# Transposed inputs, selection by pairs of token blocks, and memory attention between channel pieces in a transformer layer

### What does this kernel compute?

```python
proj = x @ w_in                       # 1024 -> 256+128+64+8 token columns, 1024 channel columns
c_q, c_kv, k_idx, idx_w, g_b, g_c, h_conv, q_mem = split(proj)
c_q, c_kv = rms_norm(c_q), rms_norm(c_kv)
# sparse attention, by blocks of 128 queries
q_lat = (c_q @ w_uq) @ w_uk * 64 ** -0.5          # 8 heads
dots  = (c_q @ w_qidx) . k_idx                    # 8 index heads
score = sum_h relu(dots_h) * idx_w_h              # causal
sel   = top_k(score, 128)
y_a   = softmax(q_lat . c_kv[sel] + bias) @ c_kv[sel] @ w_uv
y_b   = g_b * causal_conv3(g_c * h_conv)
y_c   = softmax(q_mem . (mem @ w_mem_k) / 8) @ (mem @ w_mem_v)
x     = layer_norm(ALPHA * x + concat(y_a, y_b, y_c) @ w_out)
ffn   = routed_experts(x) + shared_expert(x)      # top 8 of 64 experts
out   = layer_norm(ALPHA * x + ffn)
```

### What does the change do?

The host gives x and mem transposed, w_uk transposed, conv_w by channel, and w_in cut into token columns and eight channel pieces. The transposes of x, mem and w_uk on TensorE and their evictions are gone; x itself is loaded a second time, in one transfer late in the attention, for the residual. Token blocks 0 and 1 go through normalisation, latents and index queries ahead of blocks 2 and 3. Blocks are scored in the order 1, 2, 3; each of the sixteen rounds of block 1 stands after one head's sum of blocks 2 and 3, and the rounds of blocks 2 and 3 follow. The four memory projections stand between the dots. The latent queries (`ql`) come ahead of all channel pieces and are evicted by ScalarE alone; the first three units' logits, the memory logits and the memory transposes stand between the channel pieces. The maxima and the exponentials of memory attention read PSUM directly. ScalarE rounds the channel weights during the last dots and `qT`. w_out is loaded in two halves, later than before, and the bias table earlier.

```diff
-QBS = (3, 2, 1)
+QBS = (1, 2, 3)
+PIECES = (("qm", 0), ("qm", 1), ("gc", 0), ("hc", 0), ("gb", 0), ("gc", 1), ("hc", 1), ("gb", 1))
 FILLS_S = (
...
+    [("cT", 0), ("cT", 1), ("qiT", 0, 0), ("qiT", 0, 1)] + [("dot", 1, h) for h in range(NI)]
+    + [("cT", 2), ("cT", 3), ("qiT", 1, 0), ("qiT", 1, 1)]
+    + [("kmT", 0)] + [("dot", 2, h) for h in range(4)] + [("kmT", 1)] + [("dot", 2, h) for h in range(4, 8)]
+    + [("vm", 0)] + [("dot", 3, h) for h in range(4)] + [("vm", 1)] + [("dot", 3, h) for h in range(4, 8)]
+    + [("qT", m) for m in range(4)] + [("ql", h) for h in range(H)]
+    + [("qm", 0), ("qm", 1), ("ml", 0, 0), ("ml", 0, 1), ("gc", 0), ("ml", 1, 0), ("ml", 1, 1), ("hc", 0)]
+    + [("ml", 2, 0), ("ml", 2, 1), ("gb", 0), ("ml", 3, 0), ("ml", 3, 1), ("gc", 1)]
+    + [("pmT", 0, m) for m in range(MB)] + [("hc", 1)] + [("pmT", 1, m) for m in range(MB)] + [("gb", 1)]
+    + [("pmT", b, m) for b in (2, 3) for m in range(MB)] + [("yc", j) for j in range(2)]
...
 # SyncE
+        sp.dma_start(xT[:, 0, :, :], a["xT"][0]).then_inc(loaded["xT0"], 16)
+        for k in range(0, DK, 4):
+            sp.dma_start(w_tok[:, k:k + 4, :], w_rows(a["w_tok"])[:, k:k + 4, :]).then_inc(loaded["w_tok"], 16)
...
+        wo = a["w_out"][0].rearrange("(k p) n -> p k n", p=P)
+        sp.wait_ge(s_filled, NO_S["yc", 1] + 1)
+        sp.dma_start(w_out[:, 4:8, :], wo[:, 4:8, :]).then_inc(loaded["w_out_high"], 16)
...
+        sp.wait_ge(v_filled, NO_V[("lg", *UNITS[-1], 3)] + 1)
+        sp.dma_start(w_out[:, 0:4, :], wo[:, 0:4, :]).then_inc(loaded["w_out_low"], 16)
+        emptied_v(sp, ("lg", *UNITS[-1], 3))
+        sp.dma_start(X[:, :, :], a["x"][0].rearrange("(b p) d -> p b d", p=P)).then_inc(loaded["x"], 16)
 # GpSimd
+        for i in range(8):
+            pool.wait_ge(chan_his, i + 1)
+            pool.tensor_tensor(w_chan_lo[:, i, :, :], w_chan[:, i, :, :], chan_hi[:, i, :, :], ALU.subtract).then_inc(chan_los, 1)
 # ScalarE
         def mem_exps(b):
+            act.wait_ge(mem_maxed, 3 * (b + 1))
+            for j in range(2):
+                bk = full_s(act, ("ml", b, j))
+                for i in range(2):
+                    n = 2 * j + i
+                    act.activation(lm[b][:, n, :], bk[:, i * M:(i + 1) * M], ACT.Exp, bias=mmax[:, b, n:n + 1],
+                                   accum_out=msum[:, b, n:n + 1]).then_inc(s_emptied if i else mem_exp, 1)
...
+        att_exps(0)
+        mem_exps(0)
+        empty(("gc", 0), gcT[:, 0, :])
+        mem_exps(1)
+        act.wait_ge(bias_stored, 16)
+        empty(("hc", 0), u[:, 0, 2:])
+        mem_exps(2)
+        empty(("gb", 0), gbT[:, 0, :])
+        mem_exps(3)
+        empty(("gc", 1), gcT[:, 1, :])
+        memory_probs(0)
+        att_exps(1)
+        empty(("hc", 1), u[:, 1, 2:])
...
 # VectorE
+        for h in range(NI):
+            score(1, h)
+        causal_scores(1)
+        for n in range(2 * NI):
+            score(2 + n // NI, n % NI)
+            take_eight_q1(n)
+            if n == NI - 1:
+                causal_scores(2)
+        causal_scores(3)
...
         att_max(0)
-        for i in range(len(units)):
+        mem_max(0)
+        mem_max(1)
+        mem_norm(0)
+        mem_max(2)
+        mem_norm(1)
+        mem_max(3)
+        mem_norm(2)
+        att_max(1)
+        att_norm(0)
+        mem_norm(3)
+        for i in range(1, len(units)):
 # TensorE
+        wait_dma(pe, "w_tok", 2)
+        project(0)
+        project(1)
+        project(2)
+        latents(0)
+        latents(1)
+        wait_dma(pe, "qi")
+        index_queries(0)
+        project(3)
+        for h in range(NI):
+            dot(1, h)
+        latents(2)
+        latents(3)
+        index_queries(1)
...
+        memory_keys(0)
+        for h in range(4):
+            dot(2, h)
+        memory_keys(1)
...
+        pe.wait_ge(x_lo, TB)
+        channels(0)
+        channels(1)
+        emptied_s(pe, ("ql", H - 1))
+        logits(0)
+        memory_logits(0)
+        channels(2)
+        memory_logits(1)
+        channels(3)
+        memory_logits(2)
+        channels(4)
+        memory_logits(3)
+        logits(1)
+        channels(5)
+        memory_turned(0)
+        channels(6)
+        memory_turned(1)
+        logits(2)
+        channels(7)
+        memory_turned(2)
+        memory_turned(3)
+        emptied_s(pe, ("pmT", TB - 1, MB - 1))
+        memory_out(0)
+        memory_out(1)
```

More of the change, by code:

```diff
@@ L73 @@
 FILLS_V = (
[L74 to L77, removed]
+    [("bias", n) for n in range(2)] + [("proj", b) for b in range(TB)]
     + [("lg", q, g, h) for q, g in UNITS for h in range(4)]
@@ L113, in dram @@
         return nc.dram_tensor(name, shape, F32, kind="Internal").ap()
-    w_in = at("w_in", 0, DK, IN_COLS)
+    w_tok = at("w_tok", 0, DK, TOKEN_COLS)
+    w_chan = at("w_chan", 16, 8, DK, P)
+    w_chan_lo = at("w_chan_lo", 16, 8, DK, P, dt=F32R)
+    chan_hi = at("chan_hi", 64, 8, DK, P, dt=F32R)
     w_out = at("w_out_sb", 0, DK, D)
@@ L120, in build @@
     w_rt = at("w_rt", 40, DK, E)
[L121 to L125, removed]
+    xT = at("xT", 48, TB, DK, P)
+    xT_lo = at("xT_lo", 48, TB, DK, P, dt=F32R)
+    xT_hi = at("xT_hi", 128, TB, DK, P, dt=F32R)
+    qlT = at("qlT", 0, H, T)
+    memT = at("memT", 96, DK, M)
+    wmk = at("wmk", 104, DK, MH * HD)
     wmv = at("wmv", 88, DK, MH * HD)
-    lm = at("lm", 64, TB, MH, M)
-    pmT = at("pmT", 80, MB, MH, T)
+    lm = [at(f"lm{b}", kb, MH, M) for b, kb in enumerate((64, 68, 16, 20))]
+    pmT = [at(f"pmT{m}", kb, MH, T) for m, kb in enumerate((72, 24))]
     olT = at("olT", 64, H, T)
@@ L414, in _ @@
     def _(sp):
[L415 to L421, removed]
+        sp.dma_start(xT[:, 0, :, :], a["xT"][0]).then_inc(loaded["xT0"], 16)
+        for k in range(0, DK, 4):
+            sp.dma_start(w_tok[:, k:k + 4, :], w_rows(a["w_tok"])[:, k:k + 4, :]).then_inc(loaded["w_tok"], 16)
+        for b in range(1, TB):
+            sp.dma_start(xT[:, b, :, :], a["xT"][b]).then_inc(loaded[f"xT{b}"], 16)
+        sp.dma_start(memT[:, :, :], w_rows(a["memT"])).then_inc(loaded["mem"], 16)
         sp.dma_start(wmk[:, :, :], w_rows(a["w_mem_k"][0])).then_inc(loaded["wmk"], 16)
         sp.dma_start(wmv[:, :, :], w_rows(a["w_mem_v"][0])).then_inc(loaded["wmv"], 16)
[L424 to L429, removed]
+        for i in range(0, 8, 2):
+            sp.dma_start(w_chan[:, i:i + 2, :, :], a["w_chan"][:, i:i + 2, :, :]).then_inc(loaded["w_chan"], 16)
+        wo = a["w_out"][0].rearrange("(k p) n -> p k n", p=P)
+        sp.wait_ge(s_filled, NO_S["yc", 1] + 1)
+        sp.dma_start(w_out[:, 4:8, :], wo[:, 4:8, :]).then_inc(loaded["w_out_high"], 16)
         for name, dst, src in (("g1", g1, a["ln1_g"]), ("b1", b1, a["ln1_b"])):
@@ L527, in _ @@
         pool.wait_ge(constants, 5)
-        wait_dma(pool, "w_chan", DK // 2)
+        for b in range(TB):
+            pool.wait_ge(x_hi, b + 1)
+            pool.wait_ge(v_filled, NO_V["proj", b] + 1)
+            pool.tensor_tensor(xT_lo[:, b, :, :], xT[:, b, :, :], xT_hi[:, b, :, :], ALU.subtract).then_inc(x_lo, 1)
+        wait_dma(pool, "w_chan", 4)
         for i in range(2):
@@ L532, in _ @@
                                zeros[:, :].unsqueeze(1).to_broadcast([P, 4, 256])).then_inc(y_cleared, 16)
[L534 to L542, removed]
+        pool.wait_ge(bias_stored, 16)
+        pool.wait_ge(s_filled, NO_S["vm", MB - 1] + 1)
+        skewed = bass.AP(bias_dram.tensor, 0, [[1, P], [SKEW, H], [1, T]])
+        pool.dma_start(B[:, :, :], skewed).then_inc(loaded["bias"], 16)
+        for i in range(8):
+            pool.wait_ge(chan_his, i + 1)
+            pool.tensor_tensor(w_chan_lo[:, i, :, :], w_chan[:, i, :, :], chan_hi[:, i, :, :], ALU.subtract).then_inc(chan_los, 1)
+        wait_dma(pool, "cw")
         for c in range(2):
@@ L689, in _ @@
         four = lambda b: b[:, :].rearrange("p (k t) -> p k t", k=4)
[L690 to L694, removed]
+        act.wait_ge(constants, 4)
+        act.activation(rstd[:, 0:1], ident[:, 0:1], ACT.Sqrt)
         def sum_squares(b):
@@ L699, in sum_squares, with root_of_squares, latents, index_queries @@
             for k, (lo, n) in enumerate(((0, QR), (QR, KVR))):
[L700 to L703, removed]
+                act.wait_ge(squares, squares_before(b) + k)
                 act.activation(square[:, 0:n], proj[:, b, lo:lo + n], ACT.Square,
                                accum_out=ss[:, k, b:b + 1]).then_inc(squares, 1)
[L707 to L731, removed]
-            empty(("cT", b), latT[:, :, b * P:(b + 1) * P], view=four)
[L733 to L738, removed]
+        def root_of_squares(p):
+            act.wait_ge(normed, 7 * p + 2)
+            act.activation(rms[:, :, 2 * p:2 * p + 2], rms[:, :, 2 * p:2 * p + 2], ACT.Sqrt).then_inc(squares, 1)
+        def latents(b):
+            empty(("cT", b), latT[:, :, b * P:(b + 1) * P], view=four)
+        def index_queries(p):
+            for m in range(2):
```

(229 more changed lines are left out.)

184 lines of the change are left out of this document (44 added, 140 removed).

### What did one profiled run look like?

One profiled execution on the slowest core, in us unless ns is written; L12 is line 12 of the kernel. 1 busy time (PEld: TensorE's weight loads), 2 busy tenths in 40 slices (PEclk: granted clock), 3 DMA queues, 4 the chain that ended last, 5 costly groups with the idle time before them and its releaser, 6 DMA issues.

```text
span 1042.2 us, 13705 instructions
## 1 busy us (share of the span) xinstructions
PE 953.8 (92%) x4310; PEld 675.6 (65%) x4310; DVE 758.3 (73%) x1246; ACT 658.9 (63%) x848; POOL 606.1 (58%) x255
## 2 busy tenths in 40 slices
PE   5996996999999899999999999999999999999920
PEld 3563784554554577777777777777777677777720
DVE  0249997942675688787787778787787878787727
ACT  0345117660222488888888878887888788888722
POOL 0246061000002378887888658888887588888735
PEclk9996997999999899999999999999999999999975
DMA  9800007017106389999999999999999999999653
GB/s 339 324 5 1 1 1 275 19 62 323 41 21 252 117 305 366 351 356 359 361 372 361 362 362 375 349 364 369 359 366 348 343 346 371 355 370 361 186 142 135
DMA packets 53711, 272.91 MB, mean 262 GB/s; under 512 B 11144, under 2 KB 12424, under 8 KB 28464
## 3 DMA queue, kind: packets, MB, share of 16 engines
q1 hardware_dynamic: 35552, 230.77, 57.5%
q0 software_dynamic: 16048, 39.90, 15.2%
q10 hardware_dynamic: 2080, 1.86, 0.6%
HBM read 255.68 MB, written 33.57 MB: 278 GB/s over the span
## 4 chain that ended last, share of the span: by engine, by line
PE 75%; DVE 13%; DMA 7%; ACT 2%; issue 2%; POOL 1%; SPq 0%; DVEq 0%; POOLq 0%; ACTq 0%
PE bank L1373 67%; PE bank L1378 8%; DMA W<-in_w_e_up 4%; DVE sel L1016 2%; DVE sel L1001 2%; DVE top L1012 2%; DMA w_in<-in_w_in 1%; DVE sh_acc L1357 1%; DMA y_rows<-y,idx_u 1%; ACT w_hi L838 1%; DMA yr<-y_rows 1%; DVE w_lo L1247 1%; DVE mmax L1027 0%; DVE bn L1343 0%; DVE xgT_lo L1263 0%
## 5 line engine op out<-in xcount | busy, mean ns | idle before, releaser
L1247 DVE TENSOR_TENSOR w_lo<-W,w_hi 128x2048 fp32r<-128x2048 f32 x128 | 296.1, 2318 | 110.2 <-ACT w_hi L838 110.2
L615 POOL TENSOR_TENSOR w_lo<-W,w_hi 128x1024 fp32r<-128x1024 f32 x64 | 218.2, 3409 | 106.1 <-ACT w_hi L893 106.1
L838 ACT ACTIVATE w_hi<-W 128x2048 fp32r<-128x2048 f32 x128 | 244.8, 1915 | 54.1 <-PE bank L1373 47.0
L1373 PE MATMUL bank<-w_hi,xgT_hi 128*96 128x512 f32 x512 | 208.3, 407 | 2.9 <-issue 1.7
L1373 PE MATMUL bank<-w_hi,xgT_lo 128*96 128x512 f32 x512 | 203.7, 398 | 0.0
L1373 PE MATMUL bank<-w_lo,xgT_hi 128*96 128x512 f32 x512 | 202.7, 396 | 0.0
L599 POOL DMA_INDIRECT y_rows<-y,idx_u x64 | 193.6, 3026 | 13.2 <-issue 9.4
L593 POOL DMA_INDIRECT xg<-x_rows,idx_u x64 | 113.5, 1774 | 23.3 <-issue 19.0
L893 ACT ACTIVATE w_hi<-W 128x2048 fp32r<-128x2048 f32 x64 | 122.2, 1910 | 0.0
L1373 PE MATMUL bank<-w_hi,hT_hi 128*128 128x512 f32 x256 | 105.6, 413 | 2.8 <-POOL w_lo L615 2.8
L1373 PEld LDWEIGHTS bank<-w_hi,xgT_hi 128*96 128x96 f32 x512 | 83.6, 163 | 36.8 <-issue 3.2
(11 more groups left out here) (228 smaller groups left out, 1388.4 us busy)
## 6 DMA issues: line engine op xcount, KB each, us to landing
W<-in_w_e_gate SPq DMA_DIRECT2D x64, 1024.0 KB, 10.8
W<-in_w_e_up SPq DMA_DIRECT2D x64, 1024.0 KB, 17.8
W<-in_w_e_down SPq DMA_DIRECT2D x64, 1024.0 KB, 12.3
w_in<-in_w_in SPq DMA_DIRECT2D x4, 1024.0 KB, 20.9
y_rows<-zeros POOLq DMA_DIRECT2D x8, 512.0 KB, 7.5
w_out_sb<-in_w_out SPq DMA_DIRECT2D x1, 4096.0 KB, 12.8
yr<-y_rows SPq DMA_DIRECT2D x8, 512.0 KB, 5.7
X<-in_x SPq DMA_DIRECT2D x4, 512.0 KB, 10.4
```

Source lines behind the costliest of these rows:

```text
L615: pool.tensor_tensor(Wd_lo[s][:, 1, :], Wd[s][:, 1, :], d_hi(n)[:, 1, :], ALU.subtract).then_inc(d_lo_p, 1)
L838: act.activation(gu_hi(n, j), half(Wgu[(n + 2) % SLOTS], j), ACT.Copy).then_inc(gu_his, 1)
L1247: dve.tensor_tensor(half(Wgu_lo[s], j), half(Wgu[s], j), gu_hi(n, j), ALU.subtract).then_inc(gu_los, 1)
L1373: return pe.matmul(dst, lhsT, rhs, start=start, stop=stop)
```

### What were the times without the change?

| | before |
|---|---|
| median of 3 runs | 1043.11 us |
| profiled execution | 1044.01 us, span 1042.2 us |
| TensorE busy | 953.8 us (92%) |
| VectorE busy | 758.3 us (73%) |
| ScalarE busy | 658.9 us (63%) |
| GpSimd busy | 606.1 us (58%) |
| chain that ended last | PE 75%, DVE 13%, DMA 7%, ACT 2% |

### Faster or slower?

Change in run time: -0.56%.

The changed kernel takes 1038.82 us (median of 20 runs, 1033.04 to 1044.85) against 1043.09 us of the kernel before (20 runs, 1038.2 to 1050.91) in the same comparison. The ratio is 0.9944, 95% interval [0.9927, 0.9961], so it is faster by 4 to 8 us, where 16 to 17 us were forecast, and lies 1.8 us above the forecast range. The profiled execution took 1037.62 us, with a span of 1035.9 us.

The account below looks back on a forecast made before the run. The prediction took one transfer and TensorE, then VectorE's selection until 157.3 us, to bound the kernel ahead of the expert loop. Attention ending near 201 us against 217 us gave 1043 less 16 to 17 us, 1026.5 us, range 1013 to 1037.

Parts of the forecast that it names:

- the end of the attention stage: Attention stage ahead of the output projection: forecast to end near 201 us against 217 us before.
- TensorE free at about 131 us: After selection, forecast to end near 125 us, TensorE resumes the five remaining channel pieces from about 131 us.
- the slowed scoring: VectorE's scoring, 1556 ns at 512 columns: should mostly vanish with GpSimd's subtractions moved off it.
- The first scores: VectorE's scoring start: three projections, two latent blocks, index queries, fourth projection and eight dots bring it to about 44 us.
- The rounds of blocks 2 and 3: VectorE's selection rounds left after block 1's move: 2.1 us each, 34 us in all, ending near 125 us.
- 45 us for five pieces, logits, transposes and memory output: TensorE from about 131 us: five pieces 27 us, logits, transposes and memory output 18 us, to about 176 us.
- 25 us for the attention units: Attention units after memory output: some 25 us more, as in the last part of the old stage.
- The start: First projection on TensorE: at 13 us, with no transposes of x and mem and one x block less ahead.
- Block 1's rounds: VectorE's selection: block 1's sixteen rounds, 0.8 us each, move into the time spent waiting for scores of blocks 2 and 3.
- The late loads: Transfers of w_out and x, late in the attention: should just be hidden.
- What is won ahead of the expert loop: Expert loop, itself untouched: what is won before it should reach the end, 16 to 17 us.
- The way to the other side: TensorE's stalls before 131 us leave the lower clock (27 us more), w_out or x late: about 1056 us; slower 0.05.

### Why was the prediction right in direction and wrong in size?

**The main cause.** The change ends selection 28.5 us earlier, but arranges memory attention so that TensorE stops. The exponentials of its first logits need row maxima from VectorE, and in VectorE's program these stand behind all selection rounds. On ScalarE they also stand behind the first attention unit's exponentials, which need the selection as well: the row maxima were done at 133.1 us, that unit's exponentials at 133.8 us. The banks that those logits hold then block TensorE's next fill, for 19.0 us (115.8 to 134.75 us), with five of eight channel pieces still to do. Before, all eight ran beside selection: the last of their matmuls started at 153.9 us, selection ended at 157.3 us. With memory attention's maxima and norms moved between the rounds, the first unit's exponentials behind memory's, and two units' logits later, the wait was 1.6 us, the output projection started at 204.2 us instead of 224.9 us, and the kernel took 1017.1 us instead of 1038.8 us. With memory attention behind all eight pieces it took 1019.5 us. With half of the rounds of blocks 2 and 3 left out, which gives another output, the wait was 0.9 us and the kernel took 1021.3 us. Reordering alone, in two ways, brings back what was lost.

**Where the forecast missed.** The forecast of 1026.5 us had this mechanism, and put what it called the end of the attention stage at 201 us, against 217.1 us before. That point isn't the end: it is where ScalarE has evicted the fourth unit's output, and the last units' outputs and the output projection follow. But it is the same point in both traces, 15.5 us ahead of the projection in each, and it was at 209.4 us in the trace of the kernel after. Three terms were too small:

- *TensorE free at about 131 us.* It was 134.75 us, 3.8 us later, because selection ended at 128.8 us and not at 125 us. The step that failed ahead of it is that the slowed scoring should mostly vanish once GpSimd's subtractions are moved off it. They weren't moved off it: the last three sums of 512 columns took 1.92 us each beside 0.66 us, and the causal sum 1.5 us beside 0.2 us. With the subtractions held back until the last sum was done, all four were short again, 5.1 us in all, and the kernel took 1035.4 us (1045.5 us before in that comparison). The first scores, put at 44 us, came at 49.3 us; half a dozen short steps on VectorE and ScalarE between the last projection's end (44.9 us) and the first score had not been priced. The sums ended at 92.0 us, put at 85 to 90 us. The rounds of blocks 2 and 3 cost 2.24 us and not 2.1 us, 2 us over sixteen.
- *45 us for five pieces, logits, transposes and memory output.* They took 47.1 us (134.75 to 181.9 us). The clock can account for all of the excess: the granted clock fell to 0.66 and then 0.50 while TensorE idled, and was 0.50 until 142 us; twelve of the pieces' matmuls started 0.43 us apart instead of 0.23 us, which is 2.4 us.
- *25 us for the attention units.* They took 27.5 us (181.9 to 209.4 us). The trace before had the same stretch, from the first unit's transposes, at 28.2 us (188.9 to 217.1 us); 25 us is near what it has from the second unit's on (193.05 us, 24.1 us).

Together 3.8 + 2.1 + 2.5 = 8.4 us, so that 7.7 us of 16 remained. The wait itself was foreseen rightly; the remainder is a small difference of two large terms, and each error of 2 to 4 us fell fully on it. The medians differ by only 4.3 us. Where the other 3.4 us went isn't shown: the 7.7 us come from one execution of each kernel, and those two were 6.4 us apart.

The stretches of the kernel after around the wait show the clock (columns: length; busy time and instructions of TensorE, its weight load, VectorE, ScalarE and GpSimd; granted clock; share and GB/s of the transfers):

```profile
108.00:116.00 8.00, 7.76 (x36) 5.69 (x36) 8.00 (x22) 0.17 (x1) 0.00 (x0) 1.00 0.01 3
116.00:124.00 8.00, 0.00 (x0) 0.00 (x0) 8.00 (x23) 0.00 (x0) 0.00 (x0) 0.66 0.00 0
124.00:132.00 8.00, 0.00 (x0) 0.00 (x0) 7.96 (x28) 0.28 (x1) 0.00 (x0) 0.50 0.00 0
...
140.00:142.00 2.00, 2.00 (x6) 1.56 (x5) 0.00 (x0) 0.00 (x0) 0.00 (x0) 0.50 0.00 0
142.00:144.00 2.00, 2.00 (x9) 1.65 (x8) 0.00 (x0) 0.00 (x0) 0.00 (x0) 0.91 0.00 0
```

**What held.** The start was earlier (10.9 us; forecast 13 us, before 16.9 us). Block 1's rounds moved out of the shared rounds, which fell from 2.97 to 2.24 us each. The late loads were hidden: the second half of w_out was issued at 209.7 us and landed 7.8 us later, and x landed 12.5 us after its issue at 210.1 us, ahead of the first output matmul at 224.9 us. What is won ahead of the expert loop does reach the end, roughly: in the three kernels whose projection started 20.7, 19.9 and 16.7 us earlier than in the changed kernel, the time fell by 21.7, 17.5 and 19.4 us. From the projection's start to the end of the span it was 809.6 us before and 811.0 us after, and between 805.0 and 815.0 us in the other profiles, so a difference of a few microseconds between the gain at the projection and the gain in time isn't to be explained from one profile.

The way to the other side that had been named, TensorE at the lower clock through all remaining pieces and w_out or x late, didn't come: the clock was back by 144 us.

The Trainium skill, Perfetto Trace Analysis, section Optimization Strategy, says that where a kernel has stretches limited by different engines, interleaving them may improve it. Here the interleaving as first written started the output projection 16.7 us later than no interleaving at all (224.9 against 208.2 us). With the producers' order changed to match it started 4 us earlier than without (204.2 us), in one execution of each; the times, 1017.1 and 1019.5 us, are too near each other to show which is better.

### What carries over to other kernels?

When work is put between other work on one engine, whatever makes its inputs or empties its banks must stand as early in the program of its own engine; otherwise the ring of banks carries the wait into everything behind it. Before interleaving, go through the ring fill by fill and ask for each which instruction empties it four places earlier, and what stands ahead of that instruction. And when an engine's critical stretch is shortened, look at how much of the other engine's work was hidden under it: here the last matmul of the pieces on TensorE had started only 3.4 us ahead of the end of selection, so the 28.5 us could not be had without starting the pieces earlier too. They did start earlier, at 95.1 us instead of 109.3 us, and with the maxima between the rounds the output projection came 28.4 us earlier than in the kernel before: all that selection had won.

### What did the runs show of the hardware?

- GpSimd's subtraction of two tiles stretches some of VectorE's operations and leaves others alone. A sum of two tiles in SBUF (`scalar_tensor_tensor`, 512 columns) took 1.92 us instead of 0.66 us beside it. In the kernel before, too, it is the sums that fall beside a subtraction that are long: two of 2.57 and 2.66 us while GpSimd subtracts from 77.2 to 82.4 us, then two of 0.76 us in its pause. The eight maxima and the match that replaces them took 676 and 676 ns with the subtractions partly beside the sums, and 674 and 673 ns with all of them beside the rounds. The Trainium skill, SBUF — State Buffer, section Who interferes with whom, says that a VectorE instruction with two inputs in SBUF contends with a GpSimd instruction that reads SBUF, while one with at most one such input, outside the two-port modes, does not. The trace agrees on both counts: the sums read two tiles, the eight maxima and the match read one, and the match's eight values are loaded by an instruction of their own. So in this kernel GpSimd's subtractions belong beside the selection rounds, not beside the sums.
- An idle stretch of 19 us on TensorE was followed by 7 us of work at the lower of its two clocks (0.50, 1.2 GHz, from 134.75 to 142 us), and then the full one again.
